# A hybrid decoder trunk on eight cores: other places in the order of ten early steps and of three kinds of transfer

### What does this kernel compute?

```python
kv = layer_norm(mem, mem_ln_g, mem_ln_b) @ w_mem_kv       # keys and values, shared by both layers
mem_k = kv[..., :512].reshape(bsz, 256, 4, 128)
mem_v = kv[..., 512:].reshape(bsz, 256, 4, 128)
for layer in range(2):
    z = x @ w_in[layer]                                   # (B, S, 4608)
    za, zb, zc, zg, zx = jnp.split(z, [1024, 2048, 3072, 4096], axis=-1)
    if layer % 2 == 0:
        mix = hgrn2_mixer(za, zb, zc, zg, lb_all[0], hgrn_norm_w[0])   # ends in a per-head RMS norm
    else:
        mix = short_conv_mixer(za, zb, zc, zg, conv_w[0])              # zb * conv3(zc * zh) * silu(zg)
    q = zx.reshape(bsz, slen, 4, 128)                     # mem_cross_attn
    s = jnp.einsum('bshd,bmhd->bhsm', q, mem_k) * 128 ** -0.5
    xa = jnp.einsum('bhsm,bmhd->bshd', softmax(s), mem_v)
    y = jnp.concatenate([mix, xa], axis=-1) @ w_out[layer]
    x = layer_norm(4 ** 0.25 * x + y, ln_g[layer], ln_b[layer])
```

### What does the change do?

In steps 1 to 10 TensorE takes the values of the read of the step before, and the sum of squares of the unit before, behind the first two projections of the step; from step 10 on they stand where they stood. The projections of memory keys and values (steps 2 to 5 and 11 to 14) stand ahead of the layer 1 projections, and ScalarE drains them in the same step, ahead of that step's squares, and not at the start of the next. GpSimd issues the load of x's columns at j = 1 and not at j = 4 (but for the first block). On SyncE the memory rows are loaded at the start of the next step; the first half of w_out stands ahead of the transposition of the keys (ktok) and of the weight loads behind it, and the second half ahead of the last weight load and of the transposition of the rows (xTb).

```diff
@@ -25,6 +25,7 @@
 KEYS_BY_DMA = 24
 ROWS_BY_DMA = 2
 CASTING = 24
+SHORT_STEPS = 10
 CAT_SLOTS = {"h": 12, "x0": 5, "c": 11, "x1": 5}
 
 
@@ -227,9 +228,10 @@
         if self.memory_read(s):
             l, sb, h = self.memory_read(s)
             out += [(l, 8 * sb + h, 4)]
+        out += self.memory_parts(s)
         if self.has_unit(s - 14):
             out += [(1, s - 14, a) for a in (0, 1, 2, 3)]
-        return out + self.memory_parts(s)
+        return out
 
     def parts(self, s):
 
@@ -589,6 +591,12 @@
             project((0, u, 1), xT)
         if unit:
             project((0, u, 0), xT)
+        if 1 <= s <= SHORT_STEPS:
+
+            if k.memory_read(s - 1):
+                read_values(*k.memory_read(s - 1))
+            if k.has_unit(u - 2):
+                unit_square_sums(u - 2)
         if ends:
             unit_scores(u - 1)
         if unit:
@@ -614,6 +622,11 @@
             out_half(*tile, 1)
         if ends:
             unit_out(u - 1)
+        for part in k.memory_parts(s):
+            if part[0] == "k":
+                memory_keys(part)
+            else:
+                memory_values(part)
         if conv:
             if v % 8 == 0:
                 if v // 8 < ROWS_BY_DMA:
@@ -622,19 +635,14 @@
                     for i in range(2):
                         pe.wait_ge(S[f"xtb{i}"], 16 * 2 * (v // 8 + 1 - ROWS_BY_DMA))
             project((1, v, 0), k.xTb[v // 8 % 2])
-        if read:
+        if read and s >= SHORT_STEPS:
             read_values(*read)
-        if ends:
+        if ends and s >= SHORT_STEPS:
             unit_square_sums(u - 1)
         if conv:
             project((1, v, 1), k.xTb[v // 8 % 2])
             project((1, v, 2), k.xTb[v // 8 % 2])
             project((1, v, 3), k.xTb[v // 8 % 2])
-        for part in k.memory_parts(s):
-            if part[0] == "k":
-                memory_keys(part)
-            else:
-                memory_values(part)
 
 
 
@@ -803,12 +811,6 @@
         if k.has_unit(v - 1):
             conv_tap2(v - 1)
             conv_gate(v - 1)
-        for part in k.memory_parts(s - 1):
-            for g in k.part_groups(part):
-                if part[0] == "k":
-                    memory_keys(g, part[2])
-                else:
-                    memory_values(g, part[2])
         if k.memory_rows(s, 1):
             memory_rstd(k.memory_rows(s, 1))
         if unit:
@@ -829,6 +831,12 @@
             read_exp(*read)
         if k.memory_rows(s, 2):
             memory_columns(k.memory_rows(s, 2))
+        for part in k.memory_parts(s):
+            for g in k.part_groups(part):
+                if part[0] == "k":
+                    memory_keys(g, part[2])
+                else:
+                    memory_values(g, part[2])
         if k.has_unit(u - 1):
             unit_squares(u - 1)
         if tile and s < CASTING:
@@ -1175,7 +1183,7 @@
             halo_in(v)
         for part in k.other_casts(s):
             cast(part)
-        if j == 4 and it + 1 < k.nsb:
+        if j == (1 if it else 4) and it + 1 < k.nsb:
             load_x(it + 1)
         for part in k.unit_casts(s + 1):
             cast(part)
@@ -1299,6 +1307,8 @@
     for s in range(k.nsteps + 2):
         tile = k.out_tile(s)
         reload = tile and tile[2] == 0 and k.wo_fresh[tile[0], tile[1]]
+        if s > 0 and k.memory_rows(s, 1):
+            load_memory(k.memory_rows(s, 1))
         for part in k.unit_parts(s):
             if not k.is_cast(part):
                 load_part(part)
@@ -1310,8 +1320,6 @@
             stage(part)
         if k.other_casts(s - 1) or k.unit_casts(s):
             write_back(k.cast_no[(k.unit_casts(s) or k.other_casts(s - 1))[-1]] + 1)
-        if k.memory_rows(s):
-            load_memory(k.memory_rows(s))
         before = k.out_tile(s - 2)
         if before and before[0] == 0 and ROWS_BY_DMA <= before[1] and before[2] < 3:
             transpose_rows(*before[1:])
@@ -1320,20 +1328,19 @@
             for part in loads[:1]:
                 load_part(part)
             loads = loads[1:]
+        if reload:
+            load_out(tile[0], tile[1], 0)
         if s > KEYS_BY_DMA and k.has_unit(s - 1):
             transpose_keys(s - 1)
         for part in loads[:-1]:
             load_part(part)
         if reload:
-            load_out(tile[0], tile[1], 0)
+            load_out(tile[0], tile[1], 1)
         for part in loads[-1:]:
             load_part(part)
         before = k.out_tile(s - 1)
         if before and before[:1] + before[2:] == (0, 3) and ROWS_BY_DMA <= before[1]:
-
             transpose_rows(*before[1:])
-        if reload:
-            load_out(tile[0], tile[1], 1)
         if tile:
             load_rows(*tile)
         if s == 4:
```

### Where does the old version spend its time?

The page is one execution under the profiler, slowest core; times in us unless marked ns, Lnnn a source line. Parts: engine busy times, 40 slices in busy tenths (PEclk is TensorE's granted clock), DMA queues, the critical chain, the costliest instruction groups (busy, mean ns, idle before and its releaser), DMA issues.

```text
span 3257.5 us, 64010 instructions; the slowest of 8 cores (3225.7 to 3257.5 us)
## 1 busy us (share of the span) xinstructions
PE 3065.9 (94%) x18880; PEld 1580.1 (49%) x18880; DVE 2272.8 (70%) x4180; ACT 1891.0 (58%) x2976; POOL 551.9 (17%) x682
## 2 busy tenths in 40 slices
PE   4668889999999999999999999999999999999997
PEld 2435444555545455554545555454555555554443
DVE  4677676777767677776777777777777777776665
ACT  4555655665656566565656656565666656666533
POOL 3432331111111111111111111111111111111121
PEclk8879999999999999999999999999999999999999
DMA  9678887685866767586686858677675767767562
GB/s 278 187 242 245 290 269 219 193 201 157 222 181 198 209 184 198 166 221 182 200 209 193 204 166 215 184 205 199 200 209 175 193 197 200 208 192 192 194 207 101
DMA packets 404943, 658.56 MB, mean 202 GB/s; under 512 B 143232, under 2 KB 159616, under 8 KB 404608
## 3 DMA queue, kind: packets, MB, share of 16 engines
q1 hardware_dynamic: 387920, 637.68, 66.0%
q0 software_dynamic: 16688, 16.78, 3.8%
HBM read 548.43 MB, written 94.37 MB: 197 GB/s over the span
## 4 chain that ended last, share of the span: by engine, by line
PE 80%; DMA 9%; DVE 3%; issue 2%; SPq 2%; ACT 2%; POOL 1%; DVEq 0%; ACTq 0%; POOLq 0%
PE pbB L445 13%; PE pbA L445 12%; PE pbD L445 12%; PE pbC L445 11%; DMA wo<-woutB 8%; PE pbA L568 5%; PE pbB L568 5%; PE pbC L568 5%; PE pbD L568 3%; PE pbE L549 2%; PE pbF L553 2%; PE pbD L455 2%; PE pbA L455 2%; PE pbC L455 1%; SPq L1281 1%
## 5 line engine op out<-in xcount | busy, mean ns | idle before, releaser
L1107 POOL TENSOR_TENSOR lnmv<-lnmv,mhalf 128x1 f32<-128x1 f32 x118 | 170.7, 1446 | 1494.4 <-DVE lnmv L1018 1494.4
L445 PE MATMUL pbD<-xTb,wp 128*128 128x512 bf16 x1152 | 273.7, 381 | 0.0
L445 PE MATMUL pbC<-xTb,wp 128*128 128x512 bf16 x1152 | 273.4, 380 | 0.0
L445 PE MATMUL pbA<-xTb,wp 128*128 128x512 bf16 x1152 | 272.1, 379 | 0.0
L445 PE MATMUL pbB<-xTb,wp 128*128 128x512 bf16 x1152 | 272.1, 379 | 0.0
L445 PE MATMUL pbA<-xTa,wp 128*128 128x512 bf16 x920 | 226.8, 390 | 38.1 <-DMA xTa<-xt 29.0
L1053 DVE TENSOR_TENSOR cat_late<-sgcv 128x512 bf16<-128x512 f32 x128 | 93.5, 730 | 213.2 <-POOL sgcv L1127 208.9
L726 ACT ACTIVATE sqb<-pbH 128x512 bf16<-128x512 f32 x128 | 76.4, 597 | 261.2 <-PE pbH L525 261.1
L445 PE MATMUL pbC<-xTa,wp 128*128 128x512 bf16 x904 | 215.6, 382 | 2.2 <-ACT KT L675 2.2
L1127 POOL TENSOR_TENSOR sgcv<-zab,sgcv 128x512 f32<-128x512 f32 x128 | 162.5, 1270 | 313.8 <-ACT sgcv L789 313.8
L445 PE MATMUL pbD<-xTa,wp 128*128 128x512 bf16 x880 | 210.9, 383 | 5.0 <-DMA wp<-winB 4.2
(11 more groups left out here) (228 smaller groups left out, 6391.8 us busy)
## 6 DMA issues: line engine op xcount, KB each, us to landing
wp<-winB SPq DMA_DIRECT2D x1044, 256.0 KB, 3.3
wo<-woutB SPq DMA_DIRECT2D x116, 768.0 KB, 8.0
xres<-x SPq DMA_DIRECT2D x128, 512.0 KB, 4.5
x<-xres SPq DMA_DIRECT2D x64, 512.0 KB, 9.0
y<-xres SPq DMA_DIRECT2D x64, 512.0 KB, 4.0
winB<-wp SPq DMA_DIRECT2D x72, 256.0 KB, 9.7
xTb<-w_in SPq DMA_DIRECT2D x35, 512.0 KB, 10.2
xTa<-xt POOLq DMA_DIRECT2D x15, 1024.0 KB, 15.5
```

The source lines that it names most:

```text
L445: mm = T.matmul(p[:], lhsT=wp[:, kc, :], rhs=xT[:, kc, :], start=(kc == 0), stop=(kc == 7))
L1107: P.tensor_tensor(out=mv[:, 2:3], in0=mv[:, 1:2], in1=k.mhalf[:], op=ALU.pow).then_inc(S["lnrstd"], 1)
```

### What were the times without the change?

| | |
|---|---|
| time before, median of 3 (us) | 3260.56 (3254.23 to 3262.42) |
| the profiled execution's own time (us) | 3258.59 |
| its span on the slowest core (us) | 3257.5 |
| spans of the 8 cores (us) | 3225.7 to 3257.5 |
| TensorE matmuls busy | 3065.9 us, 94% |
| VectorE, ScalarE, GpSimd busy | 70%, 58%, 17% |
| TensorE busy from 180 to 210 us, granted clock | 16.17 of 30 us, 0.72 |
| TensorE busy from 300 to 330 us, granted clock | 26.90 of 30 us, 1.00 |
| TensorE busy from 1500 to 1600 us, granted clock | 100.00 of 100 us, 1.00 |
| DMA engines' busy share from 180 to 210 us, from 330 to 360 us | 0.63 (235 GB/s), 0.96 (318 GB/s) |
| a w_out transfer (768 KB), issue to landing, median | 8.0 us |
| an xTa transfer (1024 KB), issue to landing, median | 15.5 us |

### What was predicted before the run?

TensorE was taken to bound the kernel from 600 us on, and a loop through TensorE, ScalarE and VectorE the first 240 us; 3260.5 - 25 (w_out) - 18 (early steps) = 3217 us, between 3195 and 3246.

### What happened to the run time?

Change in run time: -1.4%.

The changed kernel takes 3214.80 us (median of 4 runs, from 3209.30 us), against 3258.89 us before (4 runs, 3254.23 to 3262.42 us): some 44 us less. The other three took 3209.30, 3212.49 and 3217.11 us, a ratio of 0.986 with a 95% interval of 0.9838 to 0.9882, or some 46 us less. The profiled execution took 3209.3 us.

The account below looks back on a forecast made before the run.

Parts of the forecast that it names:

- Its two mechanisms: Late tiles: both w_out halves issued earlier land in time; early steps: two projections fill TensorE's wait, so ScalarE's inputs are ready.
- the w_out term: Late tiles, from 600 us on: 25 us of 30.9 us of TensorE's idle time for w_out gained.
- the early term: Early steps: about 2 us from each of nine steps, 18 us of 62.4 us of TensorE's waits.
- x's columns, counted as nothing: Steady steps: x's earlier load leaves one reload's way and nears the other, which hardly stopped; no term in the sum.
- the second half at j = 6: Late tiles' reload: issue 4.8 us behind the first half's, held by the row transposition, 2.98 us of the queue.
- the even 2 us a step of the forecast: Early steps: only about 2 us from each of nine steps, as norm and weights come no sooner; 18 us.
- those for a bank that the memory read still holds: Steps with a read: scores wait for its bank to be emptied, giving some of the gain back; no size given.
- The forecast's rival, at 3280 us: Every reload: transposed keys and rows behind w_out, and x's earlier load, stop TensorE some 3 us; chance of slower 0.05.

### Why the prediction came true, and where its terms were off

**The time and the sum.** The forecast was 3217 us, as 25 us from w_out and 18 us from the early steps. Measured were 3214.80 us, 44 us less than before. Its two mechanisms held, but that the sum is right to a few microseconds is luck: in the traces the w_out term was 12.4 us too small, the early term 3.2 us too large, and x's columns, counted as nothing, cost 8.1 us, and the three offset each other to 1.1 us.

**The main cause: w_out's second half no longer stands behind the transposition of the rows, and both halves go earlier on SyncE's queue.** The output weights are loaded anew, in two halves, twice in eight steps, at the third (j = 2) and at the seventh (j = 6), and the forecast named the second half at j = 6 as the one that TensorE stopped for. With the w_out moves alone the time from unit 24 to unit 127 (a unit is one head of one block, one to a step; taken between the starts of their score matmuls, median of the eight cores) fell from 2421.9 to 2384.5 us, the very time of the whole change, and the stops of TensorE for w_out on the slowest core from 33.2 to 1.9 us. With only the second half put ahead of the transposition of the rows 26.9 of these 37.4 us came, so it is the larger lever but not the whole; the rest came with the first half ahead of the transposition of the keys and the second ahead of one more weight load, which were not tried apart.

**The size of it: 25 us were forecast, 37.4 us came.** The forecast took 25 of the 30.9 us of idle time of one matmul group, that of the late tiles (layer 1's output tiles, the reload at j = 6). It took something off where nothing was lost, left out the smaller stops at the other reload of the eight steps, j = 2 (4.9 us ahead of the layer 0 tiles), and did not see that a stop costs more than its idle time: behind five stops of 2.0 to 3.8 us the next twelve matmuls took 4.30 to 4.44 us and not 2.75, 7.9 us in all; behind the one looked at closely the granted clock read 0.50, the lower level, and not 1.00. On the slowest core this closes the account but for 2.5 us: from unit 24 to 127 it took 45.4 us more than the 2384.5 us, of which 35.0 us were idle time for w_out and 7.9 us slower matmuls. It could have been suspected before: the group's mean was 417 ns where the groups beside it, with the same shape, had 379 (after it is 392).

**The early steps: 18 us were forecast, 14.8 us came.** That is the difference of the two traces; over four traces with the old order and four with the new one it is 7 to 15 us, some 12 us in the middle. With the early order alone the first sixteen units took 328.3 us, 14.8 less than before. The mechanism, two projections put into the wait for the squares, held. Before, the chain of waits ran from the sum of squares through two projections, the first of them at a granted clock of 0.50 (start, duration, what):

```profile
224.58 0.51 ACT sqb L726
225.22 0.59 PE pbG L532
225.81 3.41 PE pbA L445 x8
229.22 2.10 PE pbB L445 x8
```

After, with the two projections in front of the sum of squares, it runs through the norm, which used to go on beside them:

```profile
217.93 0.51 ACT sqb L734
218.57 0.39 PE pbG L534
219.05 0.70 ACT rs L741
219.83 0.64 ACT rs L743
220.63 0.70 DVE rs L988
```

So only a part of the wait is won: from one sum of squares to the next it was 19.65 us (205.57 to 225.22) and is 18.20 us (200.37 to 218.57) for the same unit. The gain is not the even 2 us a step of the forecast: from unit to unit the median of the cores fell by 5.4, 3.6, 3.0 and 3.7 us behind units 0, 2, 7 and 10 and rose by 2.0 and 2.3 us behind units 1 and 9. Of 62.4 us of waits for squares and the read's values 32.5 us are gone, but the waits for the copied keys rose from 6.1 to 18.6 us, which the forecast had not named, and those for a bank that the memory read still holds from nothing to 8.1 us, as it said in words without a price.

**x's columns: counted as nothing, and they cost 8.1 us.** The forecast said that the earlier load goes out of the way of the reload at j = 6 and nearer to the one at j = 2, which hardly stopped, and let it be. It was not in the way of the first: at the reload looked at before, x's load was issued at 1625.46 us and landed 16.3 us later, 25 us ahead of the issue of w_out's first half at 1666.72 us. With x's load moved alone the kernel took some 3272 us, 14 to 25 us more than the kernel before beside it, since the reloads at j = 2 now met it; with w_out also moved these had room enough, and the steady time was the same with and without x's move (2384.5 us). What stayed was one load of fifteen, that of step 17. It falls into the stretch where the weights of layer 1 are still cast and written back and the DMA engines are full (share 0.98 to 1.00 from 380 to 420 us). Units 16 to 19 took 81.1 us with it and 73.0 us without it. The step that failed is that x's move was judged in the steady steps alone, though the diff moves it in the early ones too. Why two of the eight cores lost nothing there is open.

The Trainium skill, in "Trainium Kernel Development and Optimization", section "Key Constraints", says that transfers issued from the SP, ACT and POOL queues all run on the same 16 DMA engines and interleave. The trace agrees: x's load is issued by GpSimd and the residual rows by SyncE, and with both in flight the rows took 17.3 us, where they took about 7 with x's load put back.

**The way to the other side.** The forecast's rival, at 3280 us, was that the transposed keys and rows come late behind w_out and that x's earlier load makes TensorE stop at every reload. The first did not happen: from 600 us on TensorE waited 0.8 us in two waits for the transposed keys, and for the transposed rows not at all. The second happened only where w_out kept its late place, with x's load moved alone (3272 us).

What stays open: the memory rows' later place on SyncE's queue was not tried by itself. The kernel with everything but x's move has it and the one with the early order alone has not, and their first sixteen units took 327.9 and 328.3 us, so no effect is seen. Nor was it tried how much of the early gain is the memory projections' new place and how much that of the sums of squares.

### What carries over to other kernels?

Look, on a queue that issues in order, at what stands in front of the transfer that ends a wait: here a transposition, with time to spare of its own, took some 3 us of the queue ahead of the second 1.5 MB half, and putting that half first gave 26.9 us, with both halves moved further ahead 37.4 us. Price a stop of TensorE by its idle time and by the mean of the matmuls behind it against their neighbours'. And when a transfer is moved for the steady steps, look at its first instances too: one of fifteen loads, in the stretch where the DMA engines were full, took back a sixth of the gain (8.1 of 52.2 us).

### What was not expected of the hardware?

A stop of 2 to 4 us could leave TensorE slower for the matmuls right behind it: twelve took 4.33 us instead of 2.75 behind a stop of 2.82 us, where the granted clock read 0.50 from 1492.8 to 1496.1 us and 1.00 before the stop; but not after every stop, for those of 2.46 and 2.01 us (at 1303 and 1682 us) were followed by matmuls at full speed (2.75 us for twelve, granted clock 1.00 from 1303.0 to 1306.4 us). And once the stops are gone, the steady stretch is alike to a hundredth of a microsecond: units 28 to 127 took 2291.8 us on all eight cores with w_out's places alone (23.15 us a step), where they took 2318.3 to 2335.7 us before.
